# Adding one rope plane on GpSimd, later loads of h, another weight order and new sums in the odd attention

### What is the reference?

```python
for i in range(DEPTH):                       # DEPTH = 2
    h = h + 0.5 * swiglu(rms_norm(h, norm_ffn_a[i]), ffn_a_wg[i], ffn_a_wu[i], ffn_a_wd[i])
    hn = rms_norm(h, norm_mix[i])
    mix = even_mixer(hn, ...) if i % 2 == 0 else odd_mixer(hn, ...)
    h = h + mix
    h = h + 0.5 * swiglu(rms_norm(h, norm_ffn_b[i]), ffn_b_wg[i], ffn_b_wu[i], ffn_b_wd[i])
    gate = jax.nn.sigmoid(rms_norm(h, norm_ple[i]) @ ple_gate[i])
    h = h + gate * (p[i] @ ple_proj[i])
return rms_norm(h, final_norm)

def apply_rope(x, cos, sin):                 # two planes x1, x2 of each row
    x1, x2 = jnp.split(x, 2, axis=-1)
    return concatenate([x1 * c - x2 * s, x2 * c + x1 * s], axis=-1)

def dilated_mixture(q, k, v):                # windows 128, 512, 2048 with dilations 1, 4, 16
    outs, lses = zip(*[dilated_branch(q, k, v, w, d) for w, d in C_PATTERNS])
    alpha = jax.nn.softmax(jnp.stack(lses, 0), axis=0)
    return jnp.sum(alpha[..., None] * jnp.stack(outs, 0), axis=0)
```

### Which lines change?

- In the two projections without attention, GpSimd computes the second plane of the rope rows (the add); VectorE keeps the subtraction. The new semaphore rg counts GpSimd's part.
- The last two quarters of the load of h for chunk 1, which stood in the projection of half 1 of the odd layer at positions 58 and 63, stand behind it.
- The weight tile pp of layer 1, half 0 stands two places later in the order of loads, ahead of pg number 2.
- In the odd attention there are 7 buffers of exponentials instead of 5; in half 1 the masks come ahead of the sums' steps UF, UG and UH. VectorE copies the sum as two blocks of 64x512 instead of one of 128x1024, ScalarE takes the logarithm straight from PSUM, and GpSimd multiplies once over 128x512 instead of twice over 64x512. The banks are given back after both the copy and the logarithms.

```diff
--- before.py
+++ after.py
@@ -20,7 +20,7 @@
 NEG = -1.0e30
 NSLOT = 8
 ITERS = 15
-NEX = 5
+NEX = 7
 NEXA = 7
 LAG = 2
 
@@ -219,6 +219,10 @@
         for tb in range(4 * c, 4 * c + 4):
             for part in range(4):
                 yield ("VO", h, tb, g, part)
+
+
+def shared_rows(l, h):
+    return l == h
 
 
 def row_end(r):
@@ -395,7 +399,9 @@
             kv = [("RV", hp, c, b) for b in range(c, -1, -1)] + [("UV", hp, c, u) for u in range(2)]
             segs.append((ke, kv, [(0, ("UF", hp, c)), (1, ("UG", hp, c)), (2, ("UH", hp, c))]))
     for g in runs(segs, 1, 1, NEX):
-        out = list(g) + [("EM", s) for s in g if s[0] in ("RE", "UE")]
+        masks = [("EM", s) for s in g if s[0] in ("RE", "UE")]
+        done = [s for s in g if s[0] in ("UF", "UG", "UH")]
+        out = [s for s in g if s not in done] + (masks + done if h else done + masks)
         for s in g:
             if s[0] == "UV" and s[2] == 2 * h + 1 and s[3] == 1 and s[1] + 2 < 8:
                 out.append(("OL", h, s[1] + 2))
@@ -504,8 +510,9 @@
     yield from ple_steps(0, 1, 4, late_norm(3, 1))
     yield from gate_steps(1, 0, 1, late_norm(4, 1))
     yield from down_steps(1, 0, 1, 5)
-    yield from odd_proj(1, late_norm(5, 1), joined(quarters(("HL", 0, 1), 9, 18, 27, 36), quarters(("HL", 1, 1), 45, 54, 58, 63),
-                                                  {40: [("MOL", 0)]}))
+    yield from odd_proj(1, late_norm(5, 1), joined(quarters(("HL", 0, 1), 9, 18, 27, 36), {45: [("HL", 1, 1, 0)], 54: [("HL", 1, 1, 1)], 40: [("MOL", 0)]}))
+    yield ("HL", 1, 1, 2)
+    yield ("HL", 1, 1, 3)
     yield ("OL", 1, 0)
     yield ("OL", 1, 1)
     yield from wout_steps(1, 0, 6)
@@ -548,6 +555,7 @@
         self.used = {}
         self.rows = 0
         self.rows_at = {}
+        self.row_adds = []
         self.kept = {}
         self.turn = {}
         self.given = {}
@@ -605,11 +613,11 @@
         return min(of, key=lambda b: max(self.given.get(b, 0), self.given.get(b + 1, 0)))
 
 
-TILE_FREE = {"rp": range(12), "st0": range(12, 16), "st1": range(12, 16), "sva": range(21, 22), "out0": range(3, 19), "out1": range(3, 19)}
+TILE_FREE = {"rp": range(12), "rg": range(12), "st0": range(12, 16), "st1": range(12, 16), "sva": range(21, 22), "out0": range(3, 19), "out1": range(3, 19)}
 SEARCH_DONE = ("sc", "tp", "mk", "ia", "an", "ng", "bp", "bs")
 ATT_DONE = ("ev", "em", "af", "b3", "qs", "ml0", "ml1", "ml2", "ml3")
 ROWS_DONE = ("st0", "st1", "sva", "svb", "svo0", "svo1")
-ACT_FREE = ("st0", "st1", "rp", "sva", "out0", "out1")
+ACT_FREE = ("st0", "st1", "rp", "rg", "sva", "out0", "out1")
 
 
 def added_here(s):
@@ -662,6 +670,9 @@
             if t not in final:
                 tiles.append(t)
             final[t] = n
+    if ("pp", 1, 0) in final:
+        tiles.remove(("pp", 1, 0))
+        tiles.insert(tiles.index(("pg", 1, 0, 2)), ("pp", 1, 0))
     after = {}
     pos = -1
     for k, t in enumerate(tiles):
@@ -830,6 +841,7 @@
             joint = part == 7 and len(A.ring) > 2 and A.bank[s][0] == first + 1
             A.at[("joint",) + s] = joint
             A.at[("row",) + s] = A.rows
+            A.at[("rg",) + s] = A.row_adds[A.rows - 2] if A.rows > 1 else 0
             if part == 7:
                 A.rows += 1
             if joint:
@@ -843,11 +855,15 @@
                 A.give(A.bank[s][0], ("t2", n))
         elif k == "JA":
             n = A.up("rp", s)
+            if shared_rows(s[1], s[2]):
+                A.up("rg", s)
+            A.row_adds.append(A.now("rg"))
             A.mark(s, "t1", "t2")
             x = (n - 1) // 2 % 2
             A.at[("stg",) + s] = x, A.now(f"st{x}")
         elif k == "ST":
             A.at[("rp",) + s] = A.now("rp")
+            A.mark(s, "rg")
             x = (A.now("rp") - 1) // 2 % 2
             A.at[("stg",) + s] = x
             A.up(f"st{x}", s, by=32)
@@ -1036,7 +1052,7 @@
             v = A.up("ot", s)
             A.up("oxl", s)
             for b in range(2):
-                A.give(A.at[("acc",) + s[1:3]] + b, ("ot", v))
+                A.give(A.at[("acc",) + s[1:3]] + b, ("ot", v), ("oxl", v))
         elif k == "UG":
             A.up("ox", s)
         elif k == "UH":
@@ -1257,13 +1273,13 @@
         vO = [tile("vO", [128, NTB, 192], BF16, 152 + 18 * i) for i in range(2)]
         v4 = [tile("v4", [128, 4, 4, 192], BF16, 158 + 18 * i) for i in range(2)]
         eO = [tile("eO", [128, 2, 512], BF16, 182 + 2 * i) for i in range(NEX)]
-        tot = [tile("tot", [128, 2, 512], F32, 192 + 4 * i) for i in range(2)]
+        tot = [tile("tot", [128, 512], F32, 196 + 2 * i) for i in range(2)]
         rdo = [tile("rdo", [128, 512], F32, 200 + 2 * i) for i in range(2)]
         odm = [tile("odm", [128, 512], BF16, 204 + i) for i in range(2)]
         bandm = tile("bandm", [128, 512], BF16, 206)
 
         sems = {}
-        for name in ("oh", "cst", "cs2", "mts", "eps", "lam", "om_l", "b0", "bu") + tuple(A.n):
+        for name in ("cst", "cs2", "mts", "eps", "lam", "om_l", "b0", "bu") + tuple(A.n):
             if name != "nout":
                 sems[name] = st.enter_context(nc.semaphore("s_" + name))
 
@@ -1725,9 +1741,10 @@
                     r = rdo[n % 2]
                     if n > 2:
                         act.wait_ge("om", n - 2)
-                    act.wait_ge("ot", n)
-                    fn(r[0:64, :], tot[n % 2][64:128, 0, :], AF.Ln)
-                    fn(r[64:128, :], tot[n % 2][0:64, 1, :], AF.Ln).then_inc(sems["oxl"], 1)
+                    act.wait_ge("ev", N("ev", s))
+                    acc = A.at["acc", s[1], s[2]]
+                    fn(r[0:64, :], bank(acc)[64:128, :], AF.Ln)
+                    fn(r[64:128, :], bank(acc + 1)[0:64, :], AF.Ln).then_inc(sems["oxl"], 1)
                 elif k == "UG":
                     n = V("ox", s)
                     act.wait_ge("oxl", n)
@@ -1842,6 +1859,7 @@
                     dve.wait_ge("mm", V("mm", s))
                     if n > 1:
                         dve.wait_ge("rp", n - 1)
+                        dve.wait_ge("rg", N("rg", s))
                     if N("joint", s):
                         x, e = pair2(A.bank[s][0] - 1), slice(0, 2)
                         cos, sin = (rope[c % 2][:, q, :].unsqueeze(1).to_broadcast([128, 2, 512]) for q in range(2))
@@ -1857,7 +1875,7 @@
                     dve.wait_ge(f"st{x}", before)
                     dve.wait_ge("t1", N("t1", s))
                     dve.wait_ge("t2", N("t2", s))
-                    for e, op in ((0, ALU.subtract), (1, ALU.add)):
+                    for e, op in ((0, ALU.subtract), (1, ALU.add))[:1 if shared_rows(l, s[2]) else 2]:
                         dst, u, v = stg[2 * x + e][:, (s[4] % 2) * 512:(s[4] % 2) * 512 + 512], t1[(n - 1) % 2][:, e, :], t2[(n - 1) % 2][:, 1 - e, :]
                         if l and s[3] >= 4:
                             dst = dst.rearrange("p (r m) -> p r m", r=4)
@@ -2008,7 +2026,10 @@
                     dve.wait_ge("ev", N("ev", s))
                     if n > 2:
                         dve.wait_ge("om", n - 2)
-                    dve.op(eng.tensor_copy(out=tot[n % 2][:], in_=pair2(A.at["acc", s[1], s[2]]))).then_inc(sems["ot"], 1)
+                    for e in range(2):
+                        p = slice(64 * e, 64 * e + 64)
+                        g = dve.op(eng.tensor_copy(out=tot[n % 2][p, :], in_=bank(A.at["acc", s[1], s[2]] + e)[p, :]))
+                    g.then_inc(sems["ot"], 1)
             dve.flush()
 
 
@@ -2057,6 +2078,17 @@
                     if s[3] == 2:
                         pool.wait_ge("sa", V("sa", s) - 1)
                     pool.op(eng.tensor_tensor(out=total[:], in0=total[:], in1=sq[N("into", of)][:], op=ALU.add)).then_inc(sems["sa"], 1)
+                elif k == "JA" and shared_rows(s[1], s[2]):
+                    n = V("rp", s)
+                    x, before = N("stg", s)
+                    pool.wait_ge(f"st{x}", before)
+                    pool.wait_ge("t1", N("t1", s))
+                    pool.wait_ge("t2", N("t2", s))
+                    dst, u, v = stg[2 * x + 1][:, (s[4] % 2) * 512:(s[4] % 2) * 512 + 512], t1[(n - 1) % 2][:, 1, :], t2[(n - 1) % 2][:, 0, :]
+                    if s[1] and s[3] >= 4:
+                        dst = dst.rearrange("p (r m) -> p r m", r=4)
+                        u, v = (y.rearrange("p (m r) -> p r m", r=4) for y in (u, v))
+                    pool.op(eng.tensor_tensor(out=dst, in0=u, in1=v, op=ALU.add)).then_inc(sems["rg"], 1)
                 elif k == "P" and not added_here(s):
                     l, h, d, c = s[1:]
                     m = V("ple", s)
@@ -2103,13 +2135,9 @@
                     pool.wait_ge("ot", n)
                     pool.wait_ge("ox", n)
                     pool.wait_ge(f"os{x}", before)
-                    for e in range(2):
-                        p = slice(64 * e, 64 * e + 64)
-                        pool.op(eng.tensor_tensor(out=odm[x][p, :].rearrange("p (m r) -> p r m", r=4),
```

(8 more changed lines are left out.)

### What did one profiled run look like?

How to read it: one execution, slowest core, us unless ns; L and a number is a source line. 1 busy time by engine, 2 the same in 40 slices (tenths; PEclk the granted TensorE clock), 3 DMA queues, 4 the chain that set the end, 5 groups by cost and what they waited for, 6 DMA issues and landing times.

```text
span 3123.5 us, 43000 instructions; the slowest of 8 cores (3092.3 to 3123.5 us)
## 1 busy us (share of the span) xinstructions
PE 2888.9 (92%) x16596; PEld 1315.7 (42%) x16596; DVE 1715.2 (55%) x2677; ACT 1363.4 (44%) x1938; POOL 564.1 (18%) x776
## 2 busy tenths in 40 slices
PE   6999789898889998999999999999997999989997
PEld 2444334344334333444454445434443445534443
DVE  2214889447879977956556325642155315664116
ACT  2111256545456656667785216631111217652114
POOL 0011123110112243201000003520110002440010
PEclk9999899999999999999999999999998999999999
DMA  7458734466534334544565644443578545556433
GB/s 140 80 90 164 168 57 96 100 129 165 124 59 76 59 61 73 115 105 100 124 150 128 118 78 109 105 86 70 108 156 216 126 78 134 141 145 125 77 63 84
DMA packets 156362, 342.16 MB, mean 110 GB/s; under 512 B 38912, under 2 KB 65536, under 8 KB 156032
## 3 DMA queue, kind: packets, MB, share of 16 engines
q0 software_dynamic: 55456, 190.41, 36.5%
q1 hardware_dynamic: 100704, 149.01, 15.7%
HBM read 468.36 MB, written 60.33 MB: 169 GB/s over the span
## 4 chain that ended last, share of the span: by engine, by line
PE 72%; DVE 14%; ACT 5%; DMA 4%; issue 4%; SPq 1%; POOL 1%; DVEq 0%; ACTq 0%; POOLq 0%
PE pp L1320 71%; DVE hn L1746 3%; DVE I L1746 2%; DVE t L1743 2%; DVE mk L1751 1%; ACT eX L1588 1%; DVE eO L1743 1%; DMA qk_s<-stg 1%; DVE act L1743 1%; DVE stg L1865 1%; DMA fm_s<-stg 1%; SPq L2121 1%; ACT rb L1588 1%; DMA vO<-vs 1%; DMA kd<-fm_s 0%
## 5 line engine op out<-in xcount | busy, mean ns | idle before, releaser
L1320 PE MATMUL pp<-hn,w 128*128 128x512 bf16 x7232 | 1648.2, 384 | 72.1 <-DVE hn L1746 31.3
L1320 PEld LDWEIGHTS pp<-hn,w 128*128 128x128 bf16 x7232 | 698.9, 99 | 955.9 <-DVE hn L1746 79.2
L1320 PE MATMUL pp<-act,w 128*128 128x512 bf16 x2816 | 647.2, 381 | 12.6 <-DVE act L1743 7.9
L1743 DVE TENSOR_TENSOR act<-sg,pp 128x512 bf16<-128x512 f32 x352 | 240.3, 685 | 648.5 <-PE pp L1320 635.6
L1588 ACT ACTIVATE sg<-pp 128x512 f32<-128x512 f32 x416 | 247.0, 595 | 729.9 <-PE pp L1320 726.9
L1320 PEld LDWEIGHTS pp<-act,w 128*128 128x128 bf16 x2816 | 266.0, 98 | 315.0 <-issue 24.9
L1588 ACT ACTIVATE sq<-h 128x1024 bf16<-128x1024 f32 x144 | 151.5, 1055 | 460.6 <-DVE h L1746 240.6
L1588 ACT ACTIVATE eX<-pp 128x1024 bf16<-128x1024 f32 (+1 forms) x296 | 275.6, 977 | 138.8 <-PE pp L1320 137.9
L1746 DVE SCALAR_TENSOR_TENSOR hn<-h,gsb,rstd 128x512 bf16<-128x512 f32 x256 | 206.4, 869 | 55.4 <-ACT rstd L1588 55.4
L1746 DVE SCALAR_TENSOR_TENSOR h<-pp,h 128x512 f32<-128x512 f32 x128 | 87.8, 686 | 214.5 <-PE pp L1320 214.5
L1746 DVE SCALAR_TENSOR_TENSOR I<-rb,WI,I 128x512 f32<-128x512 f32 (+3 forms) x280 | 191.7, 684 | 23.9 <-ACT rb L1588 16.4
(11 more groups left out here) (118 smaller groups left out, 2223.5 us busy)
## 6 DMA issues: line engine op xcount, KB each, us to landing
w<-ffn_a_wg POOLq DMA_DIRECT2D x44, 512.0 KB, 7.1
w<-ffn_a_wu POOLq DMA_DIRECT2D x44, 512.0 KB, 9.1
w<-ffn_b_wg POOLq DMA_DIRECT2D x44, 512.0 KB, 6.7
w<-ffn_b_wu POOLq DMA_DIRECT2D x44, 512.0 KB, 8.3
w<-ffn_a_wd POOLq DMA_DIRECT2D x32, 512.0 KB, 7.9
hs<-h SPq DMA_DIRECT2D x32, 512.0 KB, 5.7
h<-hs SPq DMA_DIRECT2D x32, 512.0 KB, 14.7
w<-ffn_b_wd POOLq DMA_DIRECT2D x32, 512.0 KB, 7.2
```

The lines of the kernel that those rows point to most:

```text
L1320: return pe.op(eng.matmul(out, lhsT=lhsT, rhs=rhs, start=start, stop=stop))
L1743: return dve.op(eng.tensor_tensor(out=out, in0=a, in1=b, op=op))
```

### How fast was the old version?

| what | value |
|---|---|
| median time of 3 runs | 3120.12 us |
| time of the profiled execution, and the span of its slowest core | 3125.13 us, 3123.5 us |
| spans of cores 0 to 7 | 3117.0, 3100.3, 3109.9, 3123.5, 3108.2, 3096.7, 3092.3, 3104.5 us |
| PE (TensorE) busy | 2888.9 us (92%) |
| DVE (VectorE) busy | 1715.2 us (55%) |
| ACT (ScalarE) busy | 1363.4 us (44%) |
| POOL (GpSimd) busy | 564.1 us (18%) |
| chain that ended last | PE 72%, DVE 14%, ACT 5%, DMA 4%, issue 4% |
| mean DMA rate | 110 GB/s |

### What was predicted before the run?

TensorE, busy for 92% of the span, was taken to set the time. The gains summed to 25 us on the slowest core, counted as 19 us because another core becomes slowest: 3101 us, range 3084 to 3116 us.

### What happened to the run time?

The kernel now needs 0.68% less time.

The changed kernel took 3098.91 us (median of 4 runs), the kernel before 3120.19 us in its 4 runs: a ratio of 0.9932, with a 95% interval of 0.9918 to 0.9946, or 21 us less. One run of the changed kernel, 3214.13 us, was disturbed on the chip and is left out of the ratio.

The account below looks back on a forecast made before the run.

Parts of the forecast that it names:

- Only the idle stretches can shrink: Whole kernel: TensorE, busy for 92% of the span, sets the time; the change acts on four of its idle stretches.
- The weight tile: Gated embedding: pp two places later lets two odd_w_out tiles issue earlier, 9 us on this core, less on quick ones.
- Masks ahead of the sums, and two more buffers: Second odd attention: TensorE waited 10.6 us for masked or raw exponentials; masks first and two more buffers take back 4 us.
- The form of the sums: Odd attention: the cheaper multiplication on GpSimd lies off the path; no gain was counted for it.
- Late loads of h, and VectorE's catching up: Odd projection without attention: two loads moved behind it and faster VectorE catch-up give 8 of TensorE's 15 us standing.
- The even projection: Even projection without attention: VectorE drops from 3.8 to 3.1 us per pair, TensorE sets the pace; 4 us after store waits.
- The way to the slow side: Both projections: GpSimd's adds slow VectorE and delay weight loads, late h is missed in output projection; about 3130 us, slower 0.05.

### Why was the prediction right, and where its steps were not?

The kernel got 21.3 us faster; 19 us was forecast, and 3098.91 us lies in the range. The main cause is that three stretches in which TensorE is held up by other engines and by loads got shorter. In the mean of eight cores (19.3 us in all) they changed by -8.2 us (second odd attention, through two more buffers of exponentials and the new form of the sums), -6.2 us (gated embedding, through the place of one weight tile) and -4.8 us (odd projection, through the late loads or GpSimd's share, either of which does it). The even projection with the gate projection behind it changed by -2.6 us, which is not shown to come from the change, and the rest of the program gave back 2.5 us. Of single causes the largest is the seven buffers of exponentials: with the old order of steps, five of them gave 164.9 us in the second odd attention and seven 155.6 us, where the kernel before had 169.4 us.

The total came out partly by luck. The 4 us forecast for the even projection did not come as a gain that can be shown, and the second odd attention gave twice its 4 us, by two large effects of opposite sign and one that the forecast left out.

- **Only the idle stretches can shrink.** That was the premise, as TensorE was busy for 92% of the span. It was half wrong: in the mean of the cores TensorE's idle time fell by 9.5 us and its busy time by 9.9 us, for the same matmuls. Part of that is the granted clock: in the second odd attention it was 0.980 before and 0.995 after, which is 3.4 us and 0.8 us of lost time (worked out). In that stretch the idle time fell by only 1.6 us of the 8.2 us. The busy time that the clock does not account for, about 4 us there, is not explained.

- **The weight tile.** Forecast: with the weight tile pp of the gated embedding two places later in the order of loads, tiles of odd_w_out, the weights of the output projection, are loaded before TensorE needs them, for 9 us on the slowest core. This was right in mechanism and somewhat too large: the stretch shrank by 6.2 us in the mean (8 us on core 3, the slowest before), and with this tile alone in its old place 5.7 us returned, with TensorE's wait for odd_w_out. The 9 us were the load's whole time from issue to landing, 8.85 us; TensorE stood for it 6.4 us on that core and 5.1 us in the mean. The granted clock of that stretch rose as well, from 0.942 to 0.986 in the mean.

- **Masks ahead of the sums, and two more buffers.** Forecast: together they give back 4 us of the waits for exponentials and masks. This step failed. The two more buffers gave more than twice that, 9.3 us, and halved TensorE's idle time in the stretch (14.2 us with five, 7.1 us with seven, in the old order); the order cost 5.5 us. With the masks first, TensorE did not wait for masks but 10.7 us, in 7 waits, for VectorE's copy of the sums, since that copy now stood behind the masks of the next group and frees the banks that the next sums need. With the sums first and seven buffers it waited 0.9 us for exponentials, for no mask, and 4.0 us for the logarithm. Two errors of opposite sign, and a term left out (the form of the sums, next point), hid each other: the stretch gained 8.2 us, and 13.7 us with the old order.

- **The form of the sums.** Forecast: the cheaper product on GpSimd lies off the path; the copy in halves and the logarithm from PSUM had no term. The product was indeed nearly off it: done in two pieces again it cost 1.3 us in the second odd attention at seven buffers. The whole new form with five buffers was worth 4.5 us there, but cost 4.0 us in the first odd attention, so alone it is worth next to nothing. The cost is shown: the banks are free only after the logarithm, for which TensorE waited 6.3 us in the first attention and 5.2 us on core 0 in the second. The gain is not idle time, which stayed at 14 us. It goes with the granted clock, 0.980 before and 0.996 with the new form alone, or 2.7 us less lost time (worked out): the wait of 2.1 us for ScalarE near the end of the stretch, behind which the clock fell on seven of eight cores, is 0.7 us with the new form. Which of its parts shortens that wait is open.

- **Late loads of h, and VectorE's catching up.** Forecast: 8 of the 15.3 us for which TensorE stood in the odd projection, mostly from the loads. The size was about right for the slowest core (15.3 us before, 5.9 us after, not the same core) and too large in the mean, where the wait fell from 11.5 to 7.4 us and the stretch by 4.8 us. The reason was half wrong: the two measures do the same work. With only the loads of h in their old places the stretch took 133.5 us, with only the rope rows left to VectorE alone 134.9 us, with both measures in place 133.9 us, and with neither 138.2 us. With either in place the slowest store lands sooner: 29.7 us before, 26.5 us in the mean of the cores with the late loads alone and 23.1 us with GpSimd's share alone. Why that share shortens the landing, where it moves no byte, is not settled.

- **The even projection.** Forecast: VectorE at 3.8 us per pair was slower than TensorE at 3.45 us, and without one sum of 0.69 us TensorE sets the pace, for 4 us net. The first half held: the projection took 8.0 us less, TensorE's waits for rope products fell from 3.7 us to none in the mean of the cores, and with VectorE alone the projection took 6.1 us more again. The wait that takes the gain away was misplaced. It was not the stores of the rope rows but the store of the values behind them, which the search's scores wait for: it was issued 6.6 us earlier but took 17.5 us to land instead of 13.5, and the scores began only 2.5 us earlier. The gate projection behind lost 5.4 us. The two stretches together took 302.4 us before and 299.8 us after, but 299.7 us with VectorE alone for the rope rows again and 302.1 us in the kernel that kept only the new weight order and the new form of the sums; the four other kernels measured with GpSimd's share took 299.6 to 301.3 us. So GpSimd's share there is not shown to bring anything, and 2.6 us is about what kernels of the same code differ by.

- **The way to the slow side.** Forecast: GpSimd's adds hold its queue and slow VectorE, for about 3130 us. It did not come. In the even projection VectorE's rope products took 1.216 us each against 1.215 us, and in both projections TensorE waited for no weight tile. The subtraction took 0.77 us in the mean against 0.69 us, but not through the new adds: 16 of the 18 took 0.69 us, and the two others began while GpSimd added squares for a norm.

### What carries over to other kernels?

When a wait names the work that came last, ask what else the same steps release: moving the masks ahead removed every wait for a mask and made a longer one for a bank, and buffers removed it without that price. A gain ahead of a wait for a store can be given back at that wait, as here the store issued 6.6 us earlier took 4 us longer to land, so measure the stretch and the one behind it together. Before two cures of one stall are credited with its time, put back each alone and then both; here leaving out GpSimd's share cost about 1 us, leaving out the late loads nothing, and leaving out both 4.3 us. And look at TensorE's busy time and granted clock as well as at its waits: in the stretch that gained most, idle time fell by 1.6 us of 8.2 us.

### What did the runs show of the hardware?

A VectorE product of two SBUF tiles that began during a GpSimd product did not run beside it here: it ended about 0.5 us after it. In the kernel before, core 0, VectorE's products of exponentials with masks (start us, length us) and GpSimd's products of the sums, two views:

```profile
2624.52 0.69 DVE L1743 TENSOR_TENSOR eO<-eO,bandm 128x1024 bf16<-128x1024 bf16 x1 [0.22 <-ACT eO L1588]
2625.95 1.02 DVE L1743 TENSOR_TENSOR eO<-eO,bandm 128x1024 bf16<-128x1024 bf16 x1 [0.74 <-ACT eO L1588]
```

```profile
2625.15 3.04 POOL L2108 TENSOR_TENSOR odm<-tot,rdo 64x512 bf16<-64x512 f32 x2 [3.32 <-ACT rdo L1588]
```

The first mask product, begun 0.63 us ahead of GpSimd's, took 0.69 us. The second began 0.80 us into GpSimd's first product, took 1.02 us and ended 0.47 us after it. Of the 42 mask products on this core that began during a GpSimd product, four began in its last 0.2 us and took 0.68 to 0.69 us; the other 38 took 0.78 to 1.79 us and ended 0.34 to 0.48 us after GpSimd's. The Trainium skill, page "SBUF — State Buffer", section "Who interferes with whom", states that a VectorE instruction with two SBUF inputs contends with a GpSimd instruction that reads SBUF, and that one with at most one SBUF input, outside the two-port modes, does not. The traces agree on both: the rope products, which read one input from PSUM, kept 1.215 and 1.216 us, though 31 of the 36 in the even projection began during one of GpSimd's adds. The subtraction, with two SBUF inputs, began 0.03 to 0.06 us ahead of GpSimd's add in 16 of 18 cases and took 0.69 us, and the add ended 1.1 us after it. In the two other cases it began during GpSimd's add of squares and took 1.35 and 1.47 us. One of them, core 7 after the change, VectorE's and GpSimd's rows from two views:

```profile
324.61 1.35 DVE L1883 TENSOR_TENSOR stg<-t,t 128x512 bf16<-128x512 f32 x1 [0.16 <-DVE t L1760]
323.29 2.12 POOL L2080 TENSOR_TENSOR sq<-sq,sq 128x1024 bf16<-128x1024 bf16 x1
```

GpSimd's product over 64 partitions took as long as over 128: 1.50 us and 1.45 us at 512 columns (means in the second odd attention on the slowest core, before and after). Halving the count of instructions halved GpSimd's busy time on the products there, 48.0 to 23.1 us.
